# DeltaNet: the decay matrices of a wave and their product with the write strengths, made one round ahead

**Profile.** How to read it: one execution, slowest core, us unless ns; L and a number is a source line. 1 busy time by engine, 2 the same in 40 slices (tenths; PEclk the granted TensorE clock), 3 DMA queues, 4 the chain that set the end, 5 groups by cost and what they waited for, 6 DMA issues and landing times.

```text
span 2398.7 us, 52231 instructions
## 1 busy us (share of the span) xinstructions
PE 2172.0 (91%) x22734; PEld 1374.1 (57%) x22734; DVE 1606.3 (67%) x2611; ACT 1119.0 (47%) x1500; POOL 84.3 (4%) x94
## 2 busy tenths in 40 slices
PE   4999989797899999998999999897879999999894
PEld 2566688665455555554566799664644444444441
DVE  4656566676554544538646565695379999988796
ACT  3333433455342222224333433464267888877683
POOL 0000000000000000000000000000011101100001
PEclk8999989898999999999999888798789999999897
DMA  8211010161143353211110100100099999999895
GB/s 317 80 54 37 1 47 4 74 267 50 53 194 141 153 217 141 89 53 62 71 55 19 37 11 4 74 1 1 2 361 400 407 414 406 404 385 358 316 390 206
DMA packets 58292, 381.25 MB, mean 159 GB/s; under 512 B 7280, under 2 KB 8432, under 8 KB 16592
## 3 DMA queue, kind: packets, MB, share of 16 engines
q1 hardware_dynamic: 46704, 321.01, 33.9%
q0 software_dynamic: 11360, 56.89, 6.2%
HBM read 362.41 MB, written 15.47 MB: 158 GB/s over the span
## 4 chain that ended last, share of the span: by engine, by line
PE 77%; DVE 12%; ACT 5%; DMA 2%; DVEq 2%; issue 1%; ACTq 1%; SPq 0%; POOL 0%; PEldq 0%
PE ps L147 11%; PE ps L148 11%; PE ps L149 11%; PE ps L2030 7%; PE ps L2004 5%; PE ps L2005 5%; PE ps L2006 5%; PE ps L1274 2%; PE ps L324 2%; PE ps L1288 2%; DMA ring<-in_wmod 2%; PE ps L1284 1%; DVE att L1623 1%; DVE work L261 1%; PE ps L1559 1%
## 5 line engine op out<-in xcount | busy, mean ns | idle before, releaser
L147 PE MATMUL ps<-scan,work 128*128 128x512 f16 (+1 forms) x1024 | 288.4, 305 | 31.6 <-DVE work L261 21.1
L148 PE MATMUL ps<-scan,work 128*128 128x512 f16 (+1 forms) x1024 | 290.6, 305 | 0.0
L149 PE MATMUL ps<-scan,work 128*128 128x512 f16 (+1 forms) x1024 | 285.6, 305 | 0.0
L1988 DVE SCALAR_TENSOR_TENSOR work<-ring,work 128x2048 f16<-128x2048 f32 x68 | 154.2, 2288 | 21.3 <-ACT work L1984 21.3
L1711 DVE SCALAR_TENSOR_TENSOR xT<-ps,mod,xT 128x128 f32<-128x128 f32 x208 | 102.1, 544 | 93.5 <-PE ps L149 93.4
L1988 DVE SCALAR_TENSOR_TENSOR scan<-ring,scan 128x2048 f16<-128x2048 f32 x68 | 155.5, 2288 | 8.3 <-ACT scan L1984 8.3
L147 PEld LDWEIGHTS ps<-scan,work 128*128 128x128 f16 x1024 | 101.6, 99 | 100.3 <-issue 41.2
L147 PE MATMUL ps<-pj,scan 128*128 128x128 f16 (+1 forms) x544 | 150.7, 301 | 7.4 <-DVE pj L505 5.0
L1988 DVE SCALAR_TENSOR_TENSOR pj<-hT,pj 128x2048 f16<-128x2048 f32 x68 | 152.5, 2284 | 7.0 <-ACT pj L1984 7.0
L148 PE MATMUL ps<-pj,scan 128*128 128x128 f16 (+1 forms) x544 | 154.0, 301 | 0.0
L261 DVE SCALAR_TENSOR_TENSOR work<-ring,work 128x2048 f16<-128x2048 f32 x52 | 118.4, 2287 | 48.5 <-ACT work L254 48.1
(11 more groups left out here) (419 smaller groups left out, 5103.2 us busy)
## 6 DMA issues: line engine op xcount, KB each, us to landing
ring<-in_e SPq DMA_DIRECT2D x136, 1024.0 KB, 8.3
hT<-in_e SPq DMA_DIRECT2D x68, 1024.0 KB, 7.8
ring<-in_d SPq DMA_DIRECT2D x33, 1024.0 KB, 6.4
ring<-in_win SPq DMA_DIRECT2D x24, 1024.0 KB, 4.9
ring<-in_wmod SPq DMA_DIRECT2D x20, 1024.0 KB, 9.2
pj<-in_wmod POOLq DMA_DIRECT2D x12, 1024.0 KB, 7.5
hT<-in_wmod POOLq DMA_DIRECT2D x12, 1024.0 KB, 15.7
yslots<-pj POOLq DMA_DIRECT2D x17, 512.0 KB, 8.3
```

The source lines that it names most:

```text
L147: nc.tensor.matmul(out, w[0], x[0], start=start, stop=False)
L148: nc.tensor.matmul(out, w[0], x[1], start=False, stop=False)
L149: return nc.tensor.matmul(out, w[1], x[0], start=False, stop=stop)
L1988: nc.vector.scalar_tensor_tensor(msplit(n)[1], mring(n), W_SCALE, msplit(n)[0], ALU.mult, ALU.subtract).then_inc(S["m_used"], 1)
```

**Timings so far.**

- time, median of 3 runs: 2392.89 us (2387.69 to 2401.18)
- the profiled execution: 2400.43 us, span 2398.7 us
- TensorE (PE) busy: 2172.0 us, 91% of the span
- VectorE (DVE) busy: 1606.3 us, 67%
- ScalarE (ACT) busy: 1119.0 us, 47%
- mean granted clock of TensorE: 0.937 of full speed
- chain that ended last: PE 77%, DVE 12%, ACT 5%, DMA 2%

**Computes.**

```python
gc = jnp.cumsum(g.reshape(b, h, nc, L), axis=-1)
diff = gc[..., :, None] - gc[..., None, :]
dec = jnp.where(incl, jnp.exp(jnp.where(incl, diff, 0.0)), 0.0)
kk = jnp.einsum('bhcid,bhcjd->bhcij', kf, kf)
a_mat = jnp.where(strict, bf[..., :, None] * dec * kk, 0.0)
t_inv = lax.linalg.triangular_solve(eye + a_mat, eye, left_side=True, lower=True, unit_diagonal=True)
w_v = t_inv @ (bf[..., None] * vf)
w_k = t_inv @ ((bf * jnp.exp(gc))[..., None] * kf)
qk = jnp.einsum('bhcid,bhcjd->bhcij', qf, kf) * dec
q_dec = qf * jnp.exp(gc)[..., None]
k_end = kf * jnp.exp(gc[..., -1:] - gc)[..., None]

def step(s, xs):                       # one chunk
    qd, qkc, wv, wk, ke, gl = xs
    u = wv - wk @ s
    o = qd @ s + qkc @ u
    s = gl[..., None, None] * s + ke^T @ u
    return s, o
```

**Modification.** The four Relu activations a direction and the exponential behind them, which make E of a wave, leave ScalarE's slot 0 of round w and go to slots 5 (direction 0) and 6 (direction 1) of round w-1, behind the other work of those slots; for wave 0 they stand ahead of the first round. The product of E with the write strengths goes from VectorE's slot 0 of round w to the end of slot 7 of round w-1. The exponential for the queries (G_QD) stays in slot 0 and gets a signal of its own ("qe"), for which VectorE waits where it uses it. E and AT of wave w+1 lie in the buffers of wave w-1, so ScalarE now waits until VectorE is past wave w-1's last read of E, where before it waited for all of wave w-2's matmuls. The helper `interleave` counts the signals in the new order.

```diff
--- before.py
+++ after.py
@@ -1121,15 +1121,20 @@
         DVE_EARLY = (by_dir("lv0", "xt"), by_dir("x0"), ()) + tuple(
             y for v in (1, 2, 3) for y in (by_dir(f"x{v}"), ()))[:5]
         DVE_LATE = ((), by_dir("x4"), (("qd", 0),), by_dir("x5"), (), by_dir("qn"), by_dir("s0"), by_dir("s1"))
-        ACT_EARLY = (by_dir("ex", "kv"), (), by_dir("us1"), (), by_dir("us2"), (), by_dir("us3"), ())
+        ACT_AHEAD = ((), (), (), (), (), (("ex", 0),), (("ex", 1),), ())
+        ACT_EARLY = ((("qe", 0),) + by_dir("kv"), (), by_dir("us1"), (), by_dir("us2"), (), by_dir("us3"), ())
         ACT_LATE = (by_dir("us4"), (), by_dir("us5"), (), by_dir("wk"), by_dir("nm"), (), ())
 
-        def interleave(early, late):
+        def interleave(early, late, ahead=((),) * 8):
 
             n, at = 0, {}
+            for names in ahead:
+                for name in names:
+                    n += 1
+                    at[0, name] = n
             for w in range(NW + 1):
                 for i in range(8):
-                    for wave, names in ((w - 1, late[i]), (w, early[i])):
+                    for wave, names in ((w - 1, late[i]), (w, early[i]), (w + 1, ahead[i])):
                         if 0 <= wave < NW:
                             for name in names:
                                 n += 1
@@ -1137,7 +1142,7 @@
             return at
 
         PE_AT = interleave(PE_EARLY, PE_LATE)
-        DVE_AT, ACT_AT = interleave(DVE_EARLY, DVE_LATE), interleave(ACT_EARLY, ACT_LATE)
+        DVE_AT, ACT_AT = interleave(DVE_EARLY, DVE_LATE), interleave(ACT_EARLY, ACT_LATE, ACT_AHEAD)
 
         def gdn_wait(eng, kind, l, w, name, d=0):
             at = {"gdn_mm": PE_AT, "gdn_el": DVE_AT, "gdn_cp": ACT_AT}[kind]
@@ -1333,6 +1338,28 @@
         def gkv(w, d):
             return gbuf(w, G_W, 1024)[:, 512 * d:512 * d + 512]
 
+        def decay_ahead_act(act, l, w, d):
+
+            if not 0 <= w < NW:
+                return
+            if w >= 2 and d == 0:
+                gdn_wait(act, "gdn_el", l, w - 2, "x1", 1)
+            for g in range(2):
+                for m in range(2):
+                    nc.scalar.activation(gunit(w, G_E, 4 * d + 2 * g + m), scan[:, 2 * d + g, gchunk(w, d, m)],
+                                         ACT.Relu, bias=gcol(c_gc, w, d, g, m), scale=-1.0)
+            act.drain()
+            e = ghalf(gbuf(w, G_E), d)
+            nc.scalar.activation(e, e, ACT.Exp, bias=par[:, l, C_ZERO:C_ZERO + 1], scale=-1.0).then_inc(S["gdn_cp"], 1)
+
+        def decay_ahead_dve(dve, l, w):
+
+            if w < NW:
+                for d in range(2):
+                    gdn_wait(dve, "gdn_cp", l, w, "ex", d)
+                    nc.vector.tensor_tensor(gdir(gbuf(w, G_AT), d), scan[:, 4 + 2 * d:6 + 2 * d, gtok(w, d)],
+                                            gdir(gbuf(w, G_E), d), ALU.mult)
+
         def gdn_act(act, l, w, i, late):
             zero = par[:, l, C_ZERO:C_ZERO + 1]
             x = (LATE if late else EARLY)[i]
@@ -1340,14 +1367,8 @@
                 if w >= 2:
                     gdn_wait(act, "gdn_mm", l, w - 2, "C1", 1)
                 for d in range(2):
-                    for g in range(2):
-                        for m in range(2):
-                            nc.scalar.activation(gunit(w, G_E, 4 * d + 2 * g + m), scan[:, 2 * d + g, gchunk(w, d, m)],
-                                                 ACT.Relu, bias=gcol(c_gc, w, d, g, m), scale=-1.0)
-                    nc.scalar.activation(gdir(gbuf(w, G_QD), d), scan[:, 2 * d:2 * d + 2, gtok(w, d)], ACT.Exp, bias=zero)
-                    act.drain()
-                    e = ghalf(gbuf(w, G_E), d)
-                    nc.scalar.activation(e, e, ACT.Exp, bias=zero, scale=-1.0).then_inc(S["gdn_cp"], 1)
+                    ins = nc.scalar.activation(gdir(gbuf(w, G_QD), d), scan[:, 2 * d:2 * d + 2, gtok(w, d)], ACT.Exp, bias=zero)
+                ins.then_inc(S["gdn_cp"], 1)
                 for d in range(2):
                     gdn_wait(act, "gdn_mm", l, w, "PB", d)
                     nc.scalar.copy(gkv(w, d), gbank(w, 2 + d)).then_inc(S["gdn_cp"], 1)
@@ -1388,9 +1409,6 @@
                 tt(y[:, d, 1], chunks(gkv(w, d)[:, 0:256]), gcols(c_egb, w, d), ALU.mult)
 
             if x == "P":
-                for d in range(2):
-                    gdn_wait(dve, "gdn_cp", l, w, "ex", d)
-                    tt(gdir(gbuf(w, G_AT), d), scan[:, 4 + 2 * d:6 + 2 * d, gtok(w, d)], gdir(gbuf(w, G_E), d), ALU.mult)
                 dve.drain()
                 for d in range(2):
                     gdn_wait(dve, "gdn_mm", l, w, "PA", d)
@@ -1423,6 +1441,7 @@
                     for d in range(2):
                         tt(gdir4(gbuf(w, G_KE), d), chunks(gkv(w, d)[:, 0:256]), gcols(c_kec, w, d), ALU.mult)
                 elif v == 5:
+                    gdn_wait(dve, "gdn_cp", l, w, "qe")
                     for d in range(2):
                         ins = tt(gdir(gbuf(w, G_QD), d), gdir(gbuf(w, G_QD), d), pj[:, DQ:DQ + 2, gtok(w, d)], ALU.mult)
                     ins.then_inc(S["gdn_el"], 1)
@@ -1467,12 +1486,16 @@
                         gdn_pe(pe, l, w, PE_EARLY[i])
 
         def gdn_all_act(act, l):
+            for d in range(2):
+                decay_ahead_act(act, l, 0, d)
             for w in range(NW + 1):
                 for i in range(8):
                     if w > 0:
                         gdn_act(act, l, w - 1, i, True)
                     if w < NW:
                         gdn_act(act, l, w, i, False)
+                    if i in (5, 6):
+                        decay_ahead_act(act, l, w + 1, i - 5)
 
         def rpb_mask(dve, l, i):
 
@@ -1483,13 +1506,15 @@
 
         def gdn_all_dve(dve, l):
             cols_end_dve(dve, l)
-            dve.drain()
+            decay_ahead_dve(dve, l, 0)
             for w in range(NW + 1):
                 for i in range(8):
                     if w > 0:
                         gdn_dve(dve, l, w - 1, i, True)
                     if w < NW:
                         gdn_dve(dve, l, w, i, False)
+                    if i == 7:
+                        decay_ahead_dve(dve, l, w + 1)
                     if w == NW:
                         rpb_mask(dve, l, i)
                     if w == NW and i == 3:
```

**Predicted.** TensorE was taken to bound the eight overlapping rounds but for two idle stretches each. Idleness 16, layer starts 2 and clock 20 made 38 us off 2392.9, so 2355 us, range 2342 to 2377.

**After the run.** The kernel now needs 1.5% less time.

| | before | after |
|---|---|---|
| time, median | 2390.29 us (4 runs, 2382.31 to 2401.18) | 2354.85 us (4 runs, 2354.28 to 2358.89) |
| ratio | | 0.9852, 95% interval 0.9810 to 0.9894 |
| profiled execution | 2400.43 us, span 2398.7 us | 2354.91 us, span 2353.0 us |
| PE busy | 2172.0 us | 2142.8 us |
| mean granted clock | 0.937 | 0.950 |

The change makes the kernel 1.5% faster, 35 us of the median. The spans of the two profiled executions lie 45.7 us apart, because that of before was one of its longer ones.

A forecast was written before the change was run, and what follows sets the result against it.

The forecast's parts named there:

- two idle stretches of 1.22 and 1.08 us: Layer 0 overlapping round: TensorE idles before the new wave's level-mask product and the old wave's next product, otherwise works through.
- 16 of the 17.4 us idle: Eight overlapping rounds: TensorE idle 8.6 and 8.8 us, 17.4 together; 16 us taken as saved.
- two exponentials leave each layer's start: At each layer's start two exponentials of about 0.4 us leave the chain, saving 1.6 us in all.
- 20 of 30 us come back: Overlapping rounds: clock mostly stays high once the idle stretches vanish, regaining 20 of 30 us short of full speed.
- The count of 30 us: Overlapping rounds: clock of 0.94 and 0.82 put at 7 + 23 = 30 us short of full speed.
- The discount to 20: Overlapping rounds: only 20 of the 30 us of missing clock counted as regained, since it should mostly stay high.
- the strongest way to slower: Overlapping rounds: clock falls because TensorE never rests, costing 48 us against 30; 2393 to about 2405 us; slower 0.03.
- VectorE's products move to a place where TensorE has work: Overlapping rounds: VectorE's 0.43 us products leave the chain for a time when TensorE is busy.
- 16 + 2 + 20 = 38 us: Whole kernel: idleness saved, exponentials off the layer starts, and clock regained, taken off 2392.9 us to give 2355.
- the first term: Eight overlapping rounds: 16 us of TensorE idleness saved.
- the other two: Layer starts: 2 us in the sum for exponentials leaving the chain; overlapping rounds: 20 us of clock regained.

The follow-up runs named there:

- the longer filler: Kernel before, nothing moved, TensorE given 40 and 36 unread 64x64 matmuls at the two idle stretches of each overlapping round: 2392.2 us, 0.9991 of the kernel before.

**Why the prediction was right.**

The main cause of the measured gain is that TensorE no longer stands idle while the decays are made: a round takes 25.39 us instead of 28.09 at the same full clock, 8 x 2.70 = 21.6 us, and the clock, which fell at the idle stretches, stays at full speed, which is worth another 18 us or so (0.7%, 0.5 to 1.0). With ScalarE's move alone the kernel took 0.9836 of the time before, 39 us less, which is the sum of the two.

- That TensorE bounds the rounds but for two idle stretches of 1.22 and 1.08 us, both from the chain that begins with ScalarE's decays. Right: with the decays ahead, VectorE began the masks 3.47 us earlier in a round and idleness in the eight rounds fell from 17.4 us to 0.7; with VectorE delayed again by about 3.5 us, and everything else still ahead, both stretches came back and the kernel took 2388.97 us.
- That 16 of the 17.4 us idle are saved. The mechanism was right and the term too small: 21.6 us. In unbroken work the next group of 32 matmul records starts 0.93 to 0.96 us after the one before, although each is shown as 1.1 us long, so they overlap. Ahead of a wait there is nothing to overlap with; that costs about 0.2 us more at each of the two, and the trace counts it as busy. With the 2.3 us of idleness that makes 2.7 a round.
- That two exponentials leave each layer's start, 1.6 us in all. They did leave the chain, but the first round, in which one wave is alone, got shorter by only 0.34 us in layer 0 (18.66 to 18.32) and 0.12 us in layer 1 (18.67 to 18.55), 0.5 together. Up to the second product on the level masks (U1, x32 below) it was 0.52 and 0.83 us shorter, against the 0.8 foreseen for each; 0.18 and 0.71 were lost again behind it. In layer 1 the chain now begins with the products with the keys, at half clock (0.21 us for a group of four that takes 0.12 at full clock), and within the next product on the masks TensorE stood still for 0.58 us, where the profile shows nothing that it waited for. Why it did stays open. These are lines of the chain of the changed kernel:

```profile
1357.79 0.21 PE ps L1265 x4
...
1365.13 1.15 PE ps L1279 x32
...
1368.34 0.25 PE ps L1279 x7
1368.60 0.58 issue
1369.18 0.92 PE ps L1279 x25
```

- That the clock falls because of the idle stretches, and 20 of 30 us come back. Right in kind, and close in size. In the kernel before with nothing moved and the idle time filled by 38 matmuls a round whose results nobody reads, the clock was 1.00 in all eight rounds and the time 0.9926 of before. The Trainium skill, "TensorE: Matmul & The Clock Gate", Part 1, says that the slow state is the default and that activity lifts it; this trace agrees, as work without any use kept 1.00 where idleness had brought 0.94 and 0.82. The Trainium skill, same page, "A second HAM failure mode", also tells of a kernel whose short pauses between groups of matmuls were enough to make the clock oscillate; so it was here, with pauses of 1.2 and 1.1 us.
- The count of 30 us was not what the fall cost. Clock missing over a stretch is lost time only where TensorE is what one waits for: the eight rounds of the profiled execution took 248.9 us against 8 x 28.09 = 224.7 at full clock, so 24.2. And that execution (2400 us) was longer than the median (2390 to 2399 in the three sets of runs), whose share is about 18. The discount to 20 was a guess at how much would come back; in fact all of it did, from a smaller sum.
- That the strongest way to slower is a clock that falls because TensorE never rests. Refuted: the clock stayed at 1.00 through 101.5 us of nearly unbroken work in both layers, in the changed kernel and with ScalarE's move alone, and through 119.3 us with the longer filler.
- That VectorE's products move to a place where TensorE has work. True and of no use: with the product back in its old slot the kernel took 2355.93 us against 2354.85, and rounds of 25.39 us alike.

So 16 + 2 + 20 = 38 us stood for 21.6 + 0.5 + 18 = 40: the first term was too small, the other two too large. Against the 35.4 us between the two medians (25 to 45 by the interval) both sums fit. The agreement of 2355 with 2354.85 to the microsecond is luck, since the terms missed in opposite directions and the kernel before alone spreads over 20 us and more.

**What to carry to other kernels.**

Work that depends only on inputs known early belongs in an engine's idle time one round ahead; what counts is that the engine whose start sets the chain moves, and the rest of the chain need not. An idle stretch of TensorE inside dense work can cost more than its length: here 2.3 us a round cost 2.7 with the overlap that was lost, and about 2 more in clock, so look at the granted clock of the stretch behind each wait. To tell a clock effect from the wait itself, fill the wait with matmuls into an unused part of PSUM, and read their duration from the trace before choosing how many.

**What the runs showed of the hardware that was not expected.**

- The same pause led to different clocks, and one was enough. In each of the eight rounds of the profiled execution before, the first pause was 1.21 or 1.22 us. The 32 matmul records behind it took 1.15 us in four rounds, and 1.34 to 1.88 in the other four, where the clock fell within them: in round 2 of layer 1 it was 1.00 up to 1428.0 us and 0.50 from 1428.7 on (its two products behind the pauses stand below). In those four the second pause came out shorter than 1.08 us (0.35 to 0.89), because the slower products filled part of it. In three of the four rounds in which it had held, the clock was down behind the second pause, in the other it stayed at full speed. What decides between these cases was not tried and stays open.

```profile
1427.38 1.34 PE L1274 MATMUL ps<-ident,ring 64*64 64x64 f32 x32 [1.21 <-DVE ring L1369]
1429.62 1.65 PE L1274 MATMUL ps<-work 64*64 64x64 f32 x26 [0.89 <-DVE work L1437]
```

- This chance is most of the kernel's spread. Before, 19 executions on one chip went from 2381.46 to 2416.92 us, and the mean granted clock of the whole execution from 0.947 in the shortest to 0.931 in the longest. With the pauses filled ten executions stayed within 8 us (2388.08 to 2396.14) and ten within 11 (2376.91 to 2387.69), with the pauses brought back in the changed kernel ten spread over 17, and four of the changed kernel lie within 5. Removing the pauses made the kernel steadier as well as faster.
- 80 matmul records of the trace were 40 f32 matmuls of 64x64 in the program, at 58 ns apiece at full clock.
